# Modulation chunks moved to a second load queue, with VectorE's order of sums and remainders changed

### What is the reference?

```python
# w_mod and w_ada are 1024 x 6144; each is cut into 12 chunks of 512 columns
mod = silu(c) @ w_mod + b_mod                       # one row: a matrix times one vector
sh1, sc1, g1, sh2, sc2, g2 = split(mod, 6)
h = modulate(rms_norm(x, norm1_w), sh1, sc1)
q, k, v, g, f = split_proj(h @ w_in)
...
gates = sigmoid(h @ w_bg + b_bg)                    # stage "m1", gate
y = (g_r * (o @ w_ret_out) + g_f * (fft2(f).real @ w_four_out)) @ w_out   # "m1" proj, "out1"
x = x + g1 * y
h2 = modulate(rms_norm(x, norm2_w), sh2, sc2)
u = depthwise_conv3(h2 @ w_up)                      # stage "up", 11 steps
a, val = split(u, 2)
x = x + g2 * ((gelu(a) * val) @ w_down)             # stage "down", 6 steps
# second block: its own modulation mod_ada = silu(c_2) @ w_ada + b_ada ("mod2"),
# gated MLP and window attention, then 16 experts
```

### What was edited?

Modulation chunks `mod1` 5 to 11 and all of `mod2` are issued by ScalarE (`mod_load`), each at a place in its program and with the same wait for the slot; SyncE skips them. VectorE computes the sums and differences of the Fourier input before the remainder of the next chunk and the sum of chunk 5. It sums chunks 6 to 9 before `branch_rest`, takes the remainder of the first "up" chunk one tile earlier in the output projection, and in the "up" steps takes the remainder before the sum. TensorE claims the eight PSUM tiles of the "down" stage one by one as it comes to them, instead of all ahead of the first.

```diff
+        def on_scalar_queue(name):
+            return name[0] == "mod1" and name[1] >= 5 or name[0] == "mod2"
@@ SyncE
             for n in range(NCH):
+                if on_scalar_queue(order[n]):
+                    continue
@@ TensorE
-            for n in range(KT):
-                claim(pe, ("down", n))
             for j in range(6):
...
-                    t = tile(("down", n))
+                    t = tile(("down", n)) if j else claim(pe, ("down", n))
@@ ScalarE
+            def mod_load(tag, c):
+                n = chunk_at[tag, c]
+                wait_spent(act_e, n - RAW)
+                act_e.dma_start(slot(n % RAW, KT), chunks[n][0]).then_inc(S[f"landed{n % RAW}"], 16)
@@ merge_gates
+                    if tag == "m1" and i in (1, 2, 3, 7):
+                        mod_load("mod1", 10 if i == 7 else 6 + i)
                     prepare((tag, kind, part, nq))
@@ after the g tiles
+            mod_load("mod1", 5)
             prepare(("in1", 6))
             for t in range(2):
                 copy_out(("f", t), f_tok[:, t, :])
+            mod_load("mod1", 6)
@@ between_out1
+                if k == 0:
+                    mod_load("mod1", 11)
-                if k == 4:
+                if k == 3:
                     prepare(("out1", 1))
                 if k == 6:
...
+                    mod_load("mod2", 0)
@@ up steps
             for j in range(UPN):
+                if j:
+                    mod_load("mod2", j)
...
-            wait_full(act_e, ("up", UPN - 1, 3))
+            mod_load("mod2", 11)
@@ VectorE, merged_tiles
                     prepare((tag, kind, part, nq))
+                    if tag == "m1" and i < 4:
+                        mod_sum("mod1", 6 + i)
                     if i == 3:
                         branch_rest(tag, 0)
...
                         if i < 4:
-                            mod_sum("mod1", 6 + i)
                             mod_columns("mod1", 6 + i)
@@ projected, out1
-                    residual([(tag, n) for n in (5, 6)], 16, cc, 5)
+                    residual([(tag, 5)], 16, cc, 5)
                     prepare((tag, 1))
+                    residual([(tag, 6)], 16, cc, 6)
@@ Fourier input
-            prepare(("in1", 6))
-            mod_sum("mod1", 5)
             for t in range(2):
                 wait_freed(ve, ("f", t))
...
             ve.tensor_tensor(f_tok[:, 1, :], f_sums[:, 0, :], f_sums[:, 1, :], ALU.subtract).then_inc(
                 S["f_ready"], 1)
+            prepare(("in1", 6))
+            mod_sum("mod1", 5)
             mod_columns("mod1", 4)
             mod_columns("mod1", 5)
@@ up steps
                     if n == 0:
+                        prepare(("up", j))
                         if j >= PE_MODS:
                             mod_sum("mod2", j)
-                        prepare(("up", j))
```

### What did one profiled run look like?

How to read it: one execution, slowest core, us unless ns; L and a number is a source line. 1 busy time by engine, 2 the same in 40 slices (tenths; PEclk the granted TensorE clock), 3 DMA queues, 4 the chain that set the end, 5 groups by cost and what they waited for, 6 DMA issues and landing times.

```text
span 2528.3 us, 25785 instructions
## 1 busy us (share of the span) xinstructions
PE 2331.9 (92%) x11168; PEld 1526.8 (60%) x11168; DVE 897.6 (36%) x1178; ACT 620.5 (25%) x876; POOL 137.2 (5%) x129
## 2 busy tenths in 40 slices
PE   7999898989999899999999997998888899898988
PEld 5875676878788787877668786434343434343434
DVE  4937533465677524554642433010100000000102
ACT  5215222234333325414542321000000000000001
POOL 0221000120000002030000020000000000000000
PEclk8999998999999998999999998999999999999999
DMA  7220523344554422220002234999999999999994
GB/s 266 100 78 1 181 82 131 120 166 134 188 172 173 168 100 100 101 75 34 1 1 100 100 127 173 404 428 427 427 429 427 428 427 428 428 427 428 427 428 183
DMA packets 116823, 570.11 MB, mean 225 GB/s; under 512 B 5390, under 2 KB 28215, under 8 KB 92135
## 3 DMA queue, kind: packets, MB, share of 16 engines
q1 hardware_dynamic: 114960, 563.42, 55.8%
q0 software_dynamic: 1344, 4.92, 0.6%
q10 hardware_dynamic: 407, 0.13, 0.0%
HBM read 566.35 MB, written 2.10 MB: 225 GB/s over the span
## 4 chain that ended last, share of the span: by engine, by line
PE 71%; DMA 20%; DVE 4%; ACT 2%; issue 1%; POOL 0%; SPq 0%; ACTq 0%; DVEq 0%; POOLq 0%
PE ps L754 40%; DMA arena<-in_w_exp_up 9%; PE ps L1285 8%; PE ps L1348 5%; DMA arena<-in_w_exp_gate 5%; DMA weights<-in_w_exp_gate 3%; PE ps L1268 2%; PE ps L1171 1%; PE ps L1189 1%; DMA arena<-in_w_exp_down 1%; DMA weights<-in_w_branch_gate 1%; PE ps L1300 1%; PE ps L1129 1%; PE ps L993 1%; PE ps L1148 1%
## 5 line engine op out<-in xcount | busy, mean ns | idle before, releaser
L754 PE MATMUL ps<-weights_r 128*128 128x512 f32 (+1 forms) x2784 | 860.8, 389 | 8.6 <-DVE arena_r L2009 3.1
L754 PEld LDWEIGHTS ps<-weights_r 128*128 128x128 f32 x2784 | 521.6, 189 | 121.7 <-issue 15.4
L754 PE MATMUL ps<-hT_r,weights_r 128*128 128x512 f32 x1264 | 463.0, 390 | 0.0
L1285 PE MATMUL ps<-weights,arena 128*64 128x512 f32 x768 | 359.8, 626 | 68.0 <-DMA weights<-in_w_exp_up 49.7
L1287 PE MATMUL ps<-weights,arena 128*64 128x512 f32 x768 | 360.5, 627 | 0.0
L1881 DVE TENSOR_TENSOR weights_r<-weights,weights_r 128x4096 fp32r<-128x4096 f32 (+1 forms) x46 | 197.1, 4285 | 280.0 <-ACT weights_r L1431 278.2
L1285 PEld LDWEIGHTS ps<-weights,arena 128*64 128x64 f32 x768 | 107.3, 144 | 301.6 <-issue 299.6
L754 PEld LDWEIGHTS ps<-hT_r,weights_r 128*128 128x128 f32 x1264 | 238.5, 189 | 51.0 <-issue 2.2
L1431 ACT ACTIVATE weights_r<-weights 128x4096 fp32r<-128x4096 f32 (+1 forms) x46 | 161.7, 3516 | 320.0 <-PE ps L754 127.8
L754 PE MATMUL ps<-arena_r,weights_r 128*128 128x512 f32 (+1 forms) x640 | 227.0, 391 | 6.6 <-DVE mod_cols L1926 6.6
L2488 DVE TENSOR_TENSOR hT<-hT,ps 128x512 f32<-128x512 f32 x32 | 22.0, 688 | 455.9 <-PE ps L1287 455.9
(11 more groups left out here) (293 smaller groups left out, 2528.7 us busy)
## 6 DMA issues: line engine op xcount, KB each, us to landing
weights<-in_w_exp_gate SPq DMA_DIRECT2D x48, 2048.0 KB, 23.8
weights<-in_w_exp_up SPq DMA_DIRECT2D x48, 2048.0 KB, 27.0
weights<-in_w_exp_down SPq DMA_DIRECT2D x48, 2048.0 KB, 27.0
weights<-in_w_in SPq DMA_DIRECT2D x18, 2048.0 KB, 8.3
arena<-in_w_exp_gate SPq DMA_DIRECT2D x16, 2048.0 KB, 27.3
arena<-in_w_exp_up SPq DMA_DIRECT2D x16, 2048.0 KB, 28.5
arena<-in_w_exp_down SPq DMA_DIRECT2D x16, 2048.0 KB, 28.4
weights<-in_w_mod SPq DMA_DIRECT2D x12, 2048.0 KB, 8.2
```

Of the source, the lines that this page charges most:

```text
L754: last = pe.matmul(t, a if w_first else b, b if w_first else a, start=(k == 0 and n == 0), stop=(k == kt - 1 and n == len(pairs) - 1))
L1285: la = pe.matmul(bank(b0 + n)[0:64, :], xe[:, 2 * j + r, 0:64], wa[:, r, n * 512:(n + 1) * 512], start=start, stop=stop)
```

### How long did it take before?

| | |
|---|---|
| time, median of 3 runs | 2530.24 us (2530.05 to 2533.97) |
| time of the profiled execution | 2530.08 us |
| its span | 2528.3 us |
| TensorE busy with matmuls | 2331.9 us (92%) |
| VectorE busy | 897.6 us (36%) |
| ScalarE busy | 620.5 us (25%) |
| mean granted TensorE clock | 0.965 |
| the chain that ended last, by engine | PE 71%, DMA 20%, DVE 4%, ACT 2% |

### Faster or slower?

The kernel needs nearly the same time, 0.42% less.

The changed kernel took 2520.68 us (median of 6 runs, 2518.64 to 2522.16) beside 2531.66 us before, a ratio of 0.9958 (95% interval 0.9945 to 0.9971). It is about 11 us faster, but its time lies above the range that was forecast (2495 to 2512 us). The profiled execution has a span of 2518.7 us against 2528.3 us.

A forecast was written before the change was run, and what follows sets the result against it. TensorE, running matmuls back to back, was taken as the bound, so only closing its idle gaps gains. The gains sum to 29 us, less one for waits appearing behind closed gaps, giving 2502 us; range 2495 to 2512 us.

The forecast's parts named there:

- output projection and up steps have next to no idle time: In output projection and up steps TensorE has next to no idle time, so the gain there is under 1 us.
- The Fourier gap: Before the Fourier matmuls, 9.2 us idle behind VectorE's remainder and chunk 5 sum closes but for about 1 us; gain 8 us.
- The two waits in the merge: In the merge TensorE's 9.7 and 5.8 us waits for modulation sums shrink through earlier sum and load; gain about 9 and 5.8 us.
- The start of the down stage: Down stage's 6.6 us column wait: single claims and an earlier load of the first down chunk give some 6 us.
- The way to the other side that was named: ScalarE's slot waits delay high parts in eleven up steps by about 3 us each, giving 2536 us; slower by over 0.2%: 0.05.

### Why was the prediction wrong?

The forecast was 2502 us, 28 us below the 2530.24 us known at that time; 11 us came.

The step that failed is the sentence that output projection and up steps have next to no idle time, which put the change there at under 1 us. A stage with no idle time can gain nothing, but it can lose, and the forecast had no term for that from VectorE's new order. The change put VectorE's remainder of the next up chunk (the low part that is left when ScalarE's high part is subtracted) ahead of the modulation sum. With three slots in turn, the load of the next up chunk waits for the modulation sum of the step before, so load, high part, remainder and sum became one loop: 11.2 + 3.6 + 4.4 + 6.0 us, 25.8 us a step as measured from load to load, against 22.7 us of matmuls and turn. From the first up to the first down matmul it took 277.93 us instead of 262.57: 15.4 us lost where 6 were to be gained. Of these, 9.1 us are more idle time of TensorE (15.7 instead of 6.6 us), and 6.3 us are the same 1193 matmuls at a mean granted clock of 0.97 instead of 0.99. This loop is the main cause, shown by putting the sum first again and nothing else: the kernel then took 2495.83 us, and that stretch 256.22 us with TensorE busy throughout.

The loop needs a partner to cost that much. With the same order put into the kernel before, where SyncE issues all loads, the kernel took 2537.96 us and only 6.6 us were lost; there a modulation load leaves SyncE ahead of the up load, and the up transfer falls to 7.7 us after a few steps. In the change ScalarE issues it behind a gelu that waits, through VectorE, for the very sum that releases the up load; both leave within 1.5 us and share the DMA engines, 57% and 40% of their time while the up chunk comes in. With the modulation load moved ahead of the gelu, and the order left as changed, the kernel took 2506.40 us; with the modulation loads of the up steps back on SyncE, 2503.63 us.

The other steps, by their terms:

- The Fourier gap, 8 us forecast: 8.3 us came, but in part by luck. The idle time fell by 6.6 us (9.19 us before; 0.16, 0.73 and 1.74 us after, the last for the bank that the moved sum frees late, where about 1 us was expected). The other 1.7 us are the 98 matmuls from the turn of chunk 4 to the first gate matmul, 19.40 us instead of 21.14 at a mean granted clock of 1.00 instead of 0.83, which the sum had no term for.
- The two waits in the merge, 5.8 and about 9 us forecast: 17.9 us came from the first gate matmul to the first branch matmul. The trace bears the mechanism out: the sum that stood behind the first branch remainder (432.54 after 430.12 us) now stands ahead of it (398.53, then 414.56), the second gate chunk's load, which left SyncE at 352.75 us, 0.4 us behind a modulation load, now leaves at 335.88 us, and the idle time fell by 14.2 us (from 15.5 to 1.3), close to the 14.8 forecast. No run undid these two moves one at a time. The gain was larger because the clock stayed up as well: the same 419 matmuls there took 91.30 us instead of 94.98, at a mean granted clock of 1.00 instead of 0.94, which is 3.7 us that the sum left out.
- The start of the down stage, some 6 us forecast: with the whole change nothing came, because the wait for a column was replaced by one of 6.0 us for the last sum, late by the loop. With the sum first there was no wait, and the whole stretch from up to down took 6.4 us less than before (262.57 less 256.22), so the term itself was right.
- The way to the other side that was named, ScalarE held by slot waits so that each up step grows by about 3 us: the place and the size of a step were right (25.8 against 22.7 us), though in five steps and not in eleven; the mechanism was not. ScalarE held back a load, not its rounding, and with the sum put first again TensorE had no idle time there, although the second queue was the same.

The profiled executions of the whole change and of the one with the sum first are 25.8 us apart (2518.7 and 2492.9 us). Of this, 21.7 us are the stretch from the first up to the first down matmul, of which 15.7 are idle time and 6.0 the clock (262.24 against 256.22 us of matmuls). Another 2.7 us are the down matmuls (113.08 against 110.34 us for 486), which start at a lower clock after the 6.0 us wait: the mean granted clock is 0.77 in the first 12 us of the down stage and 0.98 in all of it, against 1.00 with the sum first. With the sum first the gain is 35.6 us (2531.41 less 2495.83), more than the 28 that were forecast; the clock in the Fourier stage and the merge is part of that.

### What carries over to other kernels?

A stage with no idle time can still lose: where work is moved in such a stage, write down for each buffer what frees it and what the freeing work waits for, and add up the loop around it; if it is longer than the stage's step, the loop sets the pace. A load that is put into the program of a compute engine stands behind the operation ahead of it (here it left 0.01 us after the start of a gelu that had waited 8.86 us), so look at what that operation waits for, and with which other load it will then coincide. The new order cost 6.6 us by itself and the second queue no idle time of TensorE, but together they cost 25 us, so undo each alone and also look at the pair.

### What did the runs show of the hardware?

- Two 2 MB loads issued within 1.5 us on two queues made the up transfer last 11.0 to 12.3 us; with the other load issued some 7 us ahead it lasted 7.6 us. In that second case it made no difference whether the other load came from the same queue (7.64 us) or from ScalarE's (7.62 us).
- Closing waits gave back more than the waits, as TensorE's clock stayed up. In the windows of the kernel before and of the one after (stretch, length, busy time of TensorE, its weight loads, VectorE, ScalarE, GpSimd, granted clock of TensorE, DMA share, GB/s) the merge stage shows it:

```profile
329.94:440.45 110.51, 94.98 (x419) 78.51 (x417) 41.95 (x45) 27.65 (x32) 0.00 (x0) 0.94 0.33 115
```

```profile
322.77:415.40 92.63, 91.30 (x419) 75.81 (x417) 40.51 (x43) 25.26 (x24) 0.00 (x0) 1.00 0.37 126
```

A mean of 1.00 is the upper of the clock's two levels (1.2 and 2.4 GHz) throughout; 0.94 means that a part was at the lower one, in a stretch where TensorE had stood idle for 5.8 and 9.7 us. Just behind the 5.8 us, from 382 to 407 us, it was busy throughout and the mean was 0.92. The loop in the up steps shows the same the other way: with 15.7 us of idle time the mean was 0.97, and the matmuls of that stretch took 262.24 us where they took 256.22 us at 1.00. Behind a wait of 2.08 us at 683.43 us, for example, the first matmuls took 0.63 us each, and later ones of the same shape 0.39 us. The Trainium skill, on its page TensorE: Matmul & The Clock Gate, section Part 1: The HAM clock gate, says that the clock has these two levels and follows how busy the engine has recently been. The two windows agree: the one with 15.5 us of idle time has the lower mean.
